# Eight pieces of a decoder step's side work, placed at other points of VectorE's program

**Profile.** The page is one execution under the profiler, slowest core; times in us unless marked ns, Lnnn a source line. Parts: engine busy times, 40 slices in busy tenths (PEclk is TensorE's granted clock), DMA queues, the critical chain, the costliest instruction groups (busy, mean ns, idle before and its releaser), DMA issues.

```text
span 848.8 us, 13782 instructions
## 1 busy us (share of the span) xinstructions
PE 814.5 (96%) x5080; PEld 633.7 (75%) x5080; DVE 550.3 (65%) x1006; ACT 401.4 (47%) x608; POOL 212.7 (25%) x182
## 2 busy tenths in 40 slices
PE   9999999999999999999999998998999998999985
PEld 7488679999999999668777887886866343865322
DVE  8999576566756546479752999799845131963105
ACT  7885454464343440485521695766742022750112
POOL 3811132223344321451211003324214000150002
PEclk9999999999999999999999899999999999999997
DMA  9603635655656511830500697987999999999992
GB/s 294 210 1 115 245 94 171 189 161 157 176 145 163 165 60 50 242 115 4 207 1 1 268 419 287 361 294 274 375 392 395 422 418 423 420 414 422 419 411 82
DMA packets 89474, 200.77 MB, mean 237 GB/s; under 512 B 26256, under 2 KB 48032, under 8 KB 89408
## 3 DMA queue, kind: packets, MB, share of 16 engines
q1 hardware_dynamic: 88480, 198.86, 64.2%
q10 hardware_dynamic: 576, 0.59, 0.2%
q0 software_dynamic: 352, 0.44, 0.2%
HBM read 198.25 MB, written 1.61 MB: 235 GB/s over the span
## 4 chain that ended last, share of the span: by engine, by line
PE 71%; DVE 12%; DMA 6%; SPq 5%; ACT 3%; issue 3%; POOL 1%; DVEq 0%; POOLq 0%; ACTq 0%
PE ps L1336 8%; PE ps L1335 8%; PE ps L1337 8%; PE ps L1539 6%; SPq L771 5%; DMA wraw_d<-in_moe_w_gate 4%; PE ps L1345 4%; PE ps L1429 4%; PE ps L1667 3%; PE ps L1651 3%; PE ps L1652 3%; PE ps L1654 3%; PE ps L1794 2%; PE ps L1795 2%; PE ps L1798 2%
## 5 line engine op out<-in xcount | busy, mean ns | idle before, releaser
L1335 PE MATMUL ps<-Md,split_u 128*128 128x288 f32 (+2 forms) x304 | 89.7, 295 | 0.0
L1337 PE MATMUL ps<-Md,split_u 128*128 128x288 f32 (+2 forms) x304 | 89.1, 293 | 0.0
L1851 DVE TENSOR_TENSOR xb<-xb,ps 128x288 f32<-128x288 f32 x80 | 33.2, 449 | 60.4 <-PE ps L1539 26.6
L831 POOL TENSOR_TENSOR wrnd_g<-wraw_g,wrnd_g 128x1024 fp32r<-128x1024 f32 (+1 forms) x6 | 17.1, 2847 | 177.6 <-ACT wrnd_g L1012 177.6
L1336 PE MATMUL ps<-hbr,split_u 128*128 128x288 f32 (+1 forms) x192 | 57.1, 297 | 0.0
L1851 DVE TENSOR_TENSOR wrnd_g<-wraw_g,wrnd_g 128x1376 fp32r<-128x1376 f32 (+2 forms) x31 | 48.6, 1585 | 12.9 <-ACT wrnd_g L1012 12.7
L1337 PEld LDWEIGHTS ps<-Md,split_u 128*128 128x128 f32 (+2 forms) x304 | 56.9, 187 | 0.0
L1335 PEld LDWEIGHTS ps<-Md,split_u 128*128 128x128 f32 (+2 forms) x304 | 56.8, 187 | 0.1
L1851 DVE TENSOR_TENSOR wrnd_d<-wraw_d,wrnd_d 128x1376 fp32r<-128x1376 f32 (+2 forms) x20 | 34.0, 1727 | 34.9 <-ACT wrnd_d L1012 34.9
L1006 ACT ACTIVATE split_u<-raw 128x1024 fp32r<-128x1024 f32 (+2 forms) x38 | 39.6, 1047 | 36.0 <-PE ps L1337 36.0
L1851 DVE TENSOR_TENSOR wrnd_u<-wraw_u,wrnd_u 128x1376 fp32r<-128x1376 f32 (+2 forms) x34 | 56.2, 1684 | 0.0
(11 more groups left out here) (472 smaller groups left out, 2171.1 us busy)
## 6 DMA issues: line engine op xcount, KB each, us to landing
wraw_g<-in_moe_w_gate SPq DMA_DIRECT2D x31, 688.0 KB, 10.3
wraw_u<-in_moe_w_up SPq DMA_DIRECT2D x29, 688.0 KB, 16.9
wraw_d<-in_moe_w_gate SPq DMA_DIRECT2D x22, 688.0 KB, 9.2
wraw_g<-in_moe_w_down SPq DMA_DIRECT2D x28, 512.0 KB, 14.7
wraw_u<-in_moe_w_down SPq DMA_DIRECT2D x28, 512.0 KB, 12.8
raw<-in_ffn_w_gate SPq DMA_DIRECT2D x20, 512.0 KB, 4.5
raw<-in_ffn_w_up SPq DMA_DIRECT2D x20, 512.0 KB, 4.5
raw<-in_ffn_w_down SPq DMA_DIRECT2D x20, 512.0 KB, 4.2
```

Of the source, the lines that this page charges most:

```text
L1335: pe.matmul(out, w_hi, x_hi, start=start, stop=False)
L1337: return pe.matmul(out, w_lo, x_hi, start=False, stop=stop)
L1851: return dve.tensor_tensor(o, a, b, op)
```

**Starting point.**

| | before |
|---|---|
| median of 3 runs | 844.93 us |
| the profiled execution | 850.61 us |
| its span, first to last instruction | 848.8 us |
| mean granted TensorE clock | 0.988 |
| TensorE busy | 814.5 us (96%) |
| VectorE busy | 550.3 us (65%) |
| ScalarE busy | 401.4 us (47%) |
| GpSimd busy | 212.7 us (25%) |

**Reference program.**

```python
for layer in range(DEPTH):                       # DEPTH = 2
    z = rmsnorm(x, norm_mix[layer]) @ w_in[layer]
    ya, hr, hi = s5_mixer(z[..., :512], ...)     # 32 groups, 64 complex states
    yb, vn = sgu_mixer(z[..., 512:1024], z[..., 1024:], ...)
    x = x + concat(rmsnorm(ya), rmsnorm(yb)) @ w_out[layer]
    hn2 = rmsnorm(x, norm_ffn[layer])
    x = x + (swiglu(hn2, ...) if layer % 2 == 0 else moe_swiglu(hn2, ...))

# in s5_mixer, from weights only:
ab = exp(lam * dt)                               # complex, as ab_re, ab_im
q = (ab - 1) / lam
bb = q[..., None] * b                            # complex product
```

**Modification.** The list of iterations of the dense loop at which VectorE calls `b_part` is another one. Entry 2s + half is the place of table s, that half. The operations, their order among themselves and their operands stay the same.

```diff
-B_AT = (31, 33, 45, 66, 67, 68, 69, 70)
+B_AT = (41, 44, 45, 48, 49, 52, 53, 56)
```

**After the run.** Change in run time: +1.2%.

The changed kernel took 855.26 us (median of 5 runs, 853.4 to 858.66) beside 844.34 us for the kernel before (5 runs, 843.43 to 850.61). The ratio is 1.0125, with a 95% interval of 1.0096 to 1.0153: slower by about 10.9 us. The profiled execution of the changed kernel took 856.37 us, its span is 854.5 us.

A forecast was written before the change was run, and what follows sets the result against it. TensorE was taken to bound the kernel where the change acts. Nothing removed, nothing won at the loop's end and added calls fitting VectorE's idle time summed to about 0 us: 845 us, range 841 to 850.

The forecast's parts named there:

- Nothing to be won at the end of the loop: At the loop's end: nothing to win; after five calls of 2.25 us VectorE idles 5.84 us until TensorE's last chunk.
- VectorE nearly full but not overfull: Second half's gate and up stage: seven added calls take 15.8 us of VectorE's about 18 us idle time.
- TensorE notices only a delay of more than a pair, 12.6 us: Second half's gate and up stage: a pair's eviction holds TensorE only if over one pair, about 12.6 us, late.
- a sign of room: Whole dense stage: TensorE waits for VectorE once, for 0.2 us, cited for TensorE bounding the kernel there.
- The way to the other side: Second half's stretch beside GpSimd: calls take about 4 us, evictions hold TensorE, time near 855 us; chance 0.08.

**Why the prediction was wrong.**

The main cause of the measured outcome: VectorE, loaded with seven more pieces of side work in the second half's gate and up stage, came about 8 us late to the fifth pair's eviction, and TensorE stood still for 7.1 us ahead of the down chunks. With a stop of 0.9 us earlier and 1.4 us of matmuls at half clock behind the long one, that is 9.4 of the 10.9 us lost; where the other 1.5 us went the traces don't show. Neither half of the added work does it alone: with the last three of the moved pieces put back to the end of the loop the kernel took 847.94 us, and with the two stretched ones taken out and the late ones kept 846.81 us, beside 845.24 us.

**Nothing to be won at the end of the loop: right.** The prediction read that VectorE idled for 5.84 us behind the five calls there, and that the load waiting for the last table was released by TensorE 8.5 us later. In the changed kernel that idle time is 17.00 us, and nothing starts sooner for it.

**VectorE nearly full but not overfull: wrong in the size of a piece, and in the idle time that can be filled.** The sum was seven pieces (calls of `b_part`) of 2.25 us, 15.8 us, against about 18 us of idle time. The 2.25 us had been measured at the end of the loop, where GpSimd does nothing. In the new place two calls ran beside GpSimd's low parts (raw minus rounded weights) and its largest rotation and took 7.4 and 3.7 us, 6.6 us more than counted; three multiplications went from 1.09 to 5.50 us. With GpSimd's work moved away from these two calls they took 2.2 us each, and the kernel 851.76 instead of 855.26 us. The Trainium skill, in "SBUF — State Buffer", section "Who interferes with whom", states that a VectorE instruction with two SBUF inputs contends with a GpSimd instruction that reads SBUF. By that rule, the trace agrees: these multiplications have two SBUF inputs, and they ended 0.3 us after GpSimd's second low part. A third call took 3.3 us beside a smaller rotation, and a low part of VectorE's ahead of the fifth pair 3.41 instead of 1.21 us; neither was in the sum. The kernel before showed such a stretch, a low part of 2.64 instead of 1.23 us. Nor could all of the idle time be filled: from 246 to 300 us the late VectorE still stood idle for 7.7 us, for 6.9 us of them waiting for ScalarE.

**TensorE notices only a delay of more than a pair, 12.6 us: wrong, and this step decided the outcome.** That margin was taken from the middle of the stage, where pair p + 2 takes over the banks of pair p a whole pair later, and it left out the 5.15 us that the eviction itself takes. So even there it is about 12.6 - 5.15 = 7.5 us, and 8.4 us of delay at the third pair cost 0.9 us. At the stage's end it is far less: behind the fifth pair comes only the narrow one, 6.1 us of TensorE's time, then the down chunks need the fifth pair's banks, so the margin is about 1 us. The kernel before showed how tight this end is: its only wait of that stage, 0.2 us, lies 24 matmuls into the down chunks, where they need the narrow pair's banks. The prediction read it as a sign of room. With four calls put just ahead of this eviction, and the early ones back in their old places, the kernel took 852.99 us with one stop of 5.2 us. With the last three of the changed kernel's calls put back behind it, VectorE came 2.0 us later to that eviction than in the kernel before, where the changed kernel's came 8.6 us later, and the stop was 0.4 instead of 7.1 us.

**The way to the other side was named, and given 0.08.** The prediction's slower case, calls stretched beside GpSimd until evictions hold TensorE, ends near 855 us, which is where the kernel came out. Its mechanism ran in part: two calls were stretched beside GpSimd, to 7.4 and 3.7 us, one to 3.3 us, and the other five of the stretch took about 2.2 us, so that the mean of the eight was 3.2 and not 4 us. It had the backlog outgrow the margin of a whole pair, and what it outgrew was above all the 1 us at the stage's end: with the three late calls put back, the stretched ones still in place, the kernel lost only 2.7 us. That the figure of 855 us was met is partly luck.

**What was missing altogether: the clock.** TensorE's granted clock fell from 1.00 to 0.50, from 2.4 to 1.2 GHz, during the stop of 7.1 us, and the first twelve matmuls behind it ran at that level, which adds 1.4 us to what the wait itself costs.

**What to carry to other kernels.**

A helping engine's slack is not its idle share of a stretch but its margin at each hand-over, counted to the end of its own work there. In this kernel the margin was 7.5 us inside the stage and smallest where the pattern breaks, 1 us and none at the last two hand-overs: there the next stage takes the banks sooner than the next tile would. Work that is to be woven in should stand behind the tightest hand-over, or early enough that the helper has caught up by then. And the price of a piece of work has to be taken from a place where the other engines do what they will do in its new place.

**What the runs showed of the hardware.**

Beside two low parts of GpSimd, three VectorE multiplications of 128 x 256 took 5.50 instead of 1.09 us. GpSimd lost little there: its low parts took 2.63 and 2.59 us instead of the 2.40 us that most of them take. In other places it lost more: one of them took 3.39 us beside VectorE's low parts and eviction in the kernel without calls at 48 and 49.

After a stop of 5.15 or 7.1 us TensorE's matmuls were slow from the first one on, 0.24 us apart. After one of 3.85 us the next six, from 307.61 to 308.26 us, still came 0.13 us apart, and the slow ones followed from 308.42 us. This is TensorE's timeline of the kernel in which GpSimd does nothing beside the calls at 48 and 49:

```profile
307.40 0.37 PE L1335 MATMUL ps<-Md,split_d 128*128 128x288 f32 x1 [3.85 <-DVE rs_sg L1851]
307.61 0.29 PE L1336 MATMUL ps<-Md,split_d 128*128 128x288 f32 x1
...
308.42 0.44 PE L1336 MATMUL ps<-Md,split_d 128*128 128x288 f32 x1
308.66 0.44 PE L1337 MATMUL ps<-Md,split_d 128*128 128x288 f32 x1
```
